# Last steps of the early output chunks moved to the score banks, and a residual load moved ahead of the norm rows

### Which function is being tuned?

```python
# first block: pooling mixer, then layer norm
y = pool_mixer(x, pool_w_in, pool_w_grp, pool_scale, pool_w_out)
h = layer_norm(2 ** 0.25 * x + y, ln_g, ln_b)
for i in range(2):                                  # layer 0 and layer 1
    shift, scale, gate = split(silu(c) @ w_ada[i] + b_ada[i])
    u = h * (1 + scale) + shift                     # uc likewise for the context
    q, k, v, g = split(u @ w_in)                    # 16 heads of 64
    o = attention(q, k, v)                          # layer 0: |i-j| <= 128; layer 1: 8 x 16 window with bias
    y = (o * silu(g)) @ w_out                       # output projection, where the change acts
    h = layer_norm_2(4 ** 0.25 * h + gate * y, ln_g_2[i], ln_b_2[i])
```

### What does the change do?

The kind "r" chunks leave the row of chunks that take turns in `pj`. They become `LAST`, one per score bank 0 to 3, counted by a semaphore of their own, `last_done`; VectorE reads them from the score banks. In both layers those of the first output tile run between the seven steps and the last step of the third tile's chunk, those of the second tile behind it. In layer 1 the loads of the third and fourth tile's residual are issued when the last logits are done, ahead of the loads of the norm's rows, which still wait for the last gated output.

```diff
--- before.py
+++ after.py
@@ -132,10 +132,15 @@
 
     early, first = ((0, 2), (0, 1))[layer], ((0, 2), (0,))[layer]
     row = [("p", o, n, o, 0, KT - 1) for o in range(2) for n in early] + [("o", 2, n, 2, 0, KT) for n in first]
-    row += [("r", o, n, o, KT - 1, 1) for o in range(2) for n in early] + [("o", 2, 1, 2, 0, KT)]
+    row += [("o", 2, 1, 2, 0, KT)]
     row += [("o", o, n, o, 0, KT) for o in range(3, KT) for n in first]
     row += [("o", o, 1, KT + i, 0, KT) for i, o in enumerate(OUT_AGAIN[layer])]
     return [Chunk(index + i, kind, o, n, unit + u, *ALL_CHUNKS[n], k0, steps) for i, (kind, o, n, u, k0, steps) in enumerate(row)]
+
+
+def last_steps(layer):
+
+    return [c._replace(index=4 * layer + i, kind="r", k0=KT - 1, steps=1) for i, c in enumerate(EARLY[layer])]
 
 
 A_CHUNK = GROUPS * L1_CHUNKS
@@ -146,6 +151,9 @@
 BO_CHUNKS = out_chunks(1, BO_UNIT, BO_CHUNK)
 STAGES, OUTS = (A_STAGES, B_STAGES), (AO_CHUNKS, BO_CHUNKS)
 EARLY = tuple([c for c in row if c.kind == "p"] for row in OUTS)
+LAST = tuple(last_steps(layer) for layer in range(2))
+
+LAST_END = {c.unit: c.index + 1 for row in LAST for c in row}
 AGAIN = tuple(row[-len(again):] for row, again in zip(OUTS, OUT_AGAIN))
 
 RES = tuple([[c for c in row if c.kind == "o" and c.unit == u] for u in sorted({c.unit for c in row if c.kind == "o"})]
@@ -419,6 +427,7 @@
     w_loaded = [sem(f"w_loaded{n}") for n in range(W_SLOTS)]
     w_hi_done, w_split = sem("w_hi_done"), sem("w_split")
     ada_loaded, ada_done = sem("ada_loaded"), sem("ada_done")
+    last_done = sem("last_done")
     pj_done, pj_free = sem("pj_done"), [sem("pj_free0"), sem("pj_free1")]
     const_loaded, ctx_loaded = sem("const_loaded"), sem("ctx_loaded")
     x_loaded = [sem(f"x_loaded{k}") for k in range(KT)]
@@ -533,6 +542,8 @@
 
             if n >= W_SLOTS:
                 sp.wait_ge(pj_done, UNIT_END[n - W_SLOTS])
+            if n - W_SLOTS in LAST_END:
+                sp.wait_ge(last_done, LAST_END[n - W_SLOTS])
             slot = n % W_SLOTS
             sp.dma_start(w_raw[:, slot, :], a["weights"][UNIT_SRC[n]]).then_inc(w_loaded[slot], 16)
 
@@ -609,6 +620,10 @@
             sp.wait_ge(logit_done, STEP0[layer] + 2 * PAIRS * TILES[layer])
             for n in range(2):
                 load_res(layer, n)
+            if layer == 1:
+                sp.wait_ge(gated, TILE0[1] + PAIRS * TILES[1])
+                for dst, src in ((g_row, "ln_g3"), (b_row, "ln_b3")):
+                    sp.dma_start(dst[:, :], bass.AP(tensor=a[src].tensor, offset=0, ap=[[0, P], [1, D]])).then_inc(rows_loaded, 16)
             for n in range(OUT_UNITS[layer]):
                 unit, done = (AO_UNIT, BO_UNIT)[layer] + n, n - 2
                 if unit + W_SLOTS < ALL_UNITS:
@@ -655,9 +670,6 @@
                 store_y(1, j)
         load_y(1)
         load_early(1)
-        sp.wait_ge(gated, TILE0[1] + PAIRS * TILES[1])
-        for dst, src in ((g_row, "ln_g3"), (b_row, "ln_b3")):
-            sp.dma_start(dst[:, :], bass.AP(tensor=a[src].tensor, offset=0, ap=[[0, P], [1, D]])).then_inc(rows_loaded, 16)
         load_out(1)
 
         for i in range(3, S // P - 1):
@@ -1103,6 +1115,14 @@
 
             pe.wait_ge(y_split, LOW_COUNT[0] * layer + KT - len(POOL_LOW[layer]) + [t0 for t0, _ in y_spans(layer)].index(c.t0))
 
+        def last_step(layer, c):
+
+            last_pair_there(layer, c)
+            consumed(pe, EARLY[layer][c.index % 4])
+            slot, w = c.unit % W_SLOTS, slice(c.k0 * P, (c.k0 + 1) * P)
+            product(bank(c.index % 4)[:, 0:c.tn], (w_hi[:, slot, w], w_lo[:, slot, w]),
+                    (u_hi[:, c.k0, c.t0:c.t0 + c.tn], u_lo[:, c.k0, c.t0:c.t0 + c.tn]), True, True).then_inc(last_done, 1)
+
         def output_projection(layer):
 
 
@@ -1110,9 +1130,13 @@
             third = OUTS[layer][n:n + (2, 1)[layer]]
             for c in third[1 - layer:]:
                 work(layer, [(c, 0, KT - 1)])
+            for c in LAST[layer][:2]:
+                last_step(layer, c)
             for c in third:
                 last_pair_there(layer, c)
                 work(layer, [(c, KT - 1, KT)])
+            for c in LAST[layer][2:]:
+                last_step(layer, c)
             for c in OUTS[layer][n + len(third):-len(AGAIN[layer])]:
                 last_pair_there(layer, c)
                 work(layer, [(c, 0, c.steps)])
@@ -1773,14 +1797,22 @@
                 place, count = RES_PLACE[c.index]
                 dve.wait_ge(res_loaded[place], count)
                 add = res[:, place, span]
+            g = ada[:, 24 * layer + 16 + o, c.n // 2:c.n // 2 + 1]
+            if c.kind == "r":
+                dve.wait_ge(last_done, c.index + 1)
+                dve.scalar_tensor_tensor(out, bank(c.index % 4)[:, 0:c.tn], g, add, ALU.mult, ALU.add)
+                return
             dve.wait_ge(pj_done, c.index + 1)
-            g = ada[:, 24 * layer + 16 + o, c.n // 2:c.n // 2 + 1]
             dve.scalar_tensor_tensor(out, pj[c.index % 2][:, 0:c.tn], g, add, ALU.mult, ALU.add).then_inc(pj_free[c.index % 2], 1)
 
         def output_sums(layer):
 
             dve.wait_ge(y_split, sum(LOW_COUNT[:layer + 1]))
-            for c in OUTS[layer][len(EARLY[layer]):-len(AGAIN[layer])]:
+            n = len(EARLY[layer])
+            third = OUTS[layer][n:n + (2, 1)[layer]]
+            for c in LAST[layer][:2] + third + LAST[layer][2:]:
+                residual_sum(layer, c)
+            for c in OUTS[layer][n + len(third):-len(AGAIN[layer])]:
                 residual_sum(layer, c)
             for i, c in enumerate(AGAIN[layer]):
                 if layer == 0 and i:
```

### What did one profiled run look like?

How to read it: one execution, slowest core, us unless ns; L and a number is a source line. 1 busy time by engine, 2 the same in 40 slices (tenths; PEclk the granted TensorE clock), 3 DMA queues, 4 the chain that set the end, 5 groups by cost and what they waited for, 6 DMA issues and landing times.

```text
span 2092.3 us, 36612 instructions
## 1 busy us (share of the span) xinstructions
PE 2003.7 (96%) x14756; PEld 1661.7 (79%) x14756; DVE 1096.5 (52%) x2218; ACT 823.1 (39%) x1592; POOL 818.8 (39%) x586
## 2 busy tenths in 40 slices
PE   7999999999998999999999999899999999999896
PEld 6888888888887788888887788778888888887774
DVE  5456467667755655555666525533343344344625
ACT  4100100101136465666666503535545545545501
POOL 3333323333356423212222345554354354354446
PEclk9999999999999999999999899999999999999998
DMA  4322322332224110100112233301111111112143
GB/s 161 132 93 91 111 91 81 111 101 71 91 91 148 45 34 21 44 31 28 34 34 83 80 106 104 110 30 51 57 35 51 52 41 51 51 41 74 59 138 123
DMA packets 48469, 155.99 MB, mean 75 GB/s; under 512 B 5296, under 2 KB 8240, under 8 KB 48176
## 3 DMA queue, kind: packets, MB, share of 16 engines
q1 hardware_dynamic: 47296, 152.40, 21.9%
q10 hardware_dynamic: 1008, 1.27, 0.2%
HBM read 132.94 MB, written 20.71 MB: 73 GB/s over the span
## 4 chain that ended last, share of the span: by engine, by line
PE 63%; DVE 4%; POOL 3%; issue 2%; ACT 1%; DMA 1%; DVEq 0%; SPq 0%; POOLq 0%
PE psum L840 15%; PE psum L841 14%; PE psum L842 14%; PE psum L1014 8%; PE psum L975 7%; PE psum L991 5%; POOL w_lo L680 1%; DMA w_raw<-weights_in 1%; PE psum L941 1%; PE psum L849 1%; POOL act_buf L692 1%; POOL rstd L703 0%; DVE logits L1652 0%; ACT logits L1267 0%; POOL w_hi L678 0%
## 5 line engine op out<-in xcount | busy, mean ns | idle before, releaser
L840 PE MATMUL psum<-u_hi,w_hi 128*128 128x512 f32 (+1 forms) x1440 | 546.5, 380 | 11.6 <-POOL w_lo L680 6.3
L678 POOL CAST w_hi<-w_raw 128x1024 fp32r<-128x1024 f32 x140 | 155.8, 1113 | 973.6 <-DMA w_raw<-weights_in 973.5
L841 PE MATMUL psum<-u_lo,w_hi 128*128 128x512 f32 (+1 forms) x1440 | 527.1, 366 | 0.0
L842 PE MATMUL psum<-u_hi,w_lo 128*128 128x512 f32 (+1 forms) x1440 | 526.6, 366 | 0.0
L680 POOL TENSOR_TENSOR w_lo<-w_raw,w_hi 128x1024 fp32r<-128x1024 f32 x140 | 350.3, 2502 | 11.2
L840 PEld LDWEIGHTS psum<-u_hi,w_hi 128*128 128x128 f32 x1440 | 273.7, 190 | 65.5 <-issue 14.1
L842 PEld LDWEIGHTS psum<-u_hi,w_lo 128*128 128x128 f32 x1440 | 274.0, 190 | 45.4
L841 PEld LDWEIGHTS psum<-u_lo,w_hi 128*128 128x128 f32 x1440 | 274.4, 191 | 38.8
L1267 ACT ACTIVATE logits<-logits,neg_max 128x640 f32<-128x640 f32 (+2 forms) x288 | 226.1, 785 | 64.8 <-DVE neg_max L1652 63.7
L1285 ACT ACTIVATE prob_t<-psum 128x320 f32<-128x320 f32 (+1 forms) x288 | 119.1, 414 | 328.7 <-PE psum L991 328.7
L1276 ACT ACTIVATE logits<-logits,row_rec 128x640 f32<-128x640 f32 (+1 forms) x288 | 217.8, 770 | 0.0
(11 more groups left out here) (149 smaller groups left out, 3018.6 us busy)
## 6 DMA issues: line engine op xcount, KB each, us to landing
w_raw<-weights_in SPq DMA_DIRECT2D x140, 512.0 KB, 3.5
w_ada<-w_ada_in SPq DMA_DIRECT2D x48, 512.0 KB, 3.5
residual<-act_buf SPq DMA_DIRECT2D x4, 2048.0 KB, 7.3
tab<-bias_tab_in SPq DMA_DIRECT2D x16, 496.5 KB
res<-residual SPq DMA_DIRECT2D x26, 256.0 KB, 3.5
act_buf<-x_t_in SPq DMA_DIRECT2D x8, 512.0 KB, 13.3
staged<-a_y SPq DMA_DIRECT2D x6, 640.0 KB, 2.9
y_all<-staged SPq DMA_DIRECT2D x6, 640.0 KB, 8.9
```

The costliest lines, as they stand in the source:

```text
L678: pool.tensor_copy(w_hi[:, slot, :], w_raw[:, slot, :]).then_inc(w_hi_done, 1)
L840: pe.matmul(out, wh, xh, start=first, stop=False)
L841: pe.matmul(out, wh, xl, start=False, stop=False)
L842: return pe.matmul(out, wl, xh, start=False, stop=last)
```

### How long did it take before?

| | before |
|---|---|
| time, median of 3 runs | 2092.91 us (2092.69 to 2093.26) |
| the profiled execution's own time | 2094.13 us |
| its span | 2092.3 us |
| TensorE matmuls busy | 2003.7 us (96%), 14756 instructions |
| VectorE, ScalarE, GpSimd busy | 52%, 39%, 39% |
| chain that ended last, TensorE's share | 63% |
| mean granted TensorE clock over the span | 0.983 |
| granted clock, 1330 to 1980 us (layer 1's attention) | 0.99 |
| granted clock, 2005 to 2050 us (layer 1's projection) | 1.00 |

### What happened to the run time?

Change in run time: -0.41%.

| | before | changed |
|---|---|---|
| time, median of 20 executions each, side by side | 2093.2 us | 2084.35 us |
| lowest and highest | 2089.74, 2096.34 | 2080.27, 2090.69 |
| ratio changed to before | | 0.9959, 95% interval 0.9953 to 0.9966 |
| span of the profiled execution | 2092.3 us | 2084.1 us |
| mean granted TensorE clock in it | 0.983 | 0.986 |

The ratio makes 8.6 us (0.0041 x 2093.2; the interval 7.1 to 9.8), against 5.8 us forecast.

What follows compares the result with a forecast made beforehand. TensorE was taken to set the end, idling for late pj banks in both output projections. Savings of 3.45 us and 2.35 us summed to 5.8 us, giving 2087.1 us; with a few tenths of loss, 2087.3 us, range 2085.8 to 2090.0 us.

Steps and rivals of the forecast that it cites:

- TensorE sets the end, and the time of its waits comes back whole: Both output projections: TensorE idles because the two pj banks come free late; the change removes those waits and no arithmetic.
- The next whole chunk starts 2.35 us sooner in layer 0 and 3.45 us sooner in layer 1: Output projections: next whole chunk near 1210.2 instead of 1212.55 us in layer 0, 2001.20 instead of 2004.65 in layer 1.
- The fourth tile's weights come just in time, with 0.3 us to spare: Layer 1's projection: weight load issued near 1999.3 us, ready near 2006.4, needed near 2006.7; a few tenths of loss allowed.
- Outside the two projections nothing changes, so 5.8 us come off the 2092.91 us of before: Whole kernel: only the projections' waits were counted, 5.8 us saved, giving 2087.1 us.
- the sum: Savings in the two output projections: 3.45 us in layer 1 and 2.35 us in layer 0, together 5.8 us.
- The named way to a slower kernel: Layer 1's attention, 650 us: clock 0.98 instead of 0.99 loses 6.6 us, about 2093.8 us; slower by over 0.2%: 0.04.

Runs made afterwards that it cites:

- repeated comparison: The changed kernel, unaltered, run again beside the kernel before on the same chip: 2084.17 us against 2092.09 us, ratio 0.9965 (0.9953 to 0.9977).

### Why was the prediction wrong in its size, and right in its mechanism?

The main cause of the gain is what was forecast: TensorE no longer waits for PSUM banks in the two output projections. Before, the last steps of the first two output tiles took turns in two banks with the other chunks, so TensorE waited 0.5 to 0.7 us for VectorE's sums in layer 0, and in layer 1 once for 2.76 us, as the third tile's bank was held until its residual had landed. Of the 8.20 us between the two profiled executions, those two stretches give 2.29 + 3.57 = 5.9 us; the forecast was 2.35 + 3.45 = 5.8. Each half alone gave its share: with only layer 0 changed the kernel took 0.9989 of the time before (2.3 us, interval 0.2 to 4.4) and its trace gained 2.41 us in layer 0's projection; with only layer 1 changed, banks and order of the loads both, it took 0.9982 (3.8 us, interval 1.5 to 6.1) and its trace gained 3.54 us in layer 1's.

- *TensorE sets the end, and the time of its waits comes back whole.* Right. Behind each projection the traces keep what they gained: from 1273 to 1318 us the distance to the trace of before moves by 0.14 us at most, and from layer 1's projection to the end by 0.01 us.
- *The next whole chunk starts 2.35 us sooner in layer 0 and 3.45 us sooner in layer 1.* Right: 2.34 us and 5.75 - 2.27 = 3.48 us in the timelines.
- *The fourth tile's weights come just in time, with 0.3 us to spare, since the first tile's last steps go first and free their slot.* Right in number: the split ended at 2001.79 us and TensorE began at 2002.10. How thin that is was shown with the residual loads back behind the norm rows: the weights landed 1.1 us later and TensorE waited 0.79 us for their split. What the order of the steps is worth alone was not tried.
- *Outside the two projections nothing changes, so 5.8 us come off the 2092.91 us of before.* This step failed: the sum put everything else at nothing, and the measured 2084.35 us lie 1.5 us below the lowest time of the range, 2085.8 to 2090.0 us. The clock was thought of only as a way to a slower kernel, and the 2092.91 us were a median of three executions within 0.6 us of each other. In 20 executions before ranged over 6.6 us and the changed kernel over 10.4. In the traces the granted clock falls to 1.2 GHz for some microseconds at the same places of the program, near 650, 700 (not in the kernel with the new order of the loads alone), 1150, 1360 and 1940 us, and for how long differs from execution to execution. Up to 1195 us, where no edit acts, the profiled changed kernel was already 1.7 us ahead, while in a second trace of the same kernel it was 1.2 us behind.

How much of the measured 8.6 us is then the change? Over all 120 executions with a recorded mean clock, a straight line for the clock with a level of its own for each kernel and comparison leaves a scatter of 1.2 us, and 0.001 of clock goes with 1.2 us of time. At a clock of 0.985 it puts before at 2091.5 and 2091.7 us (28 and 16 executions) and the changed kernel at 2085.5 and 2085.4 us (20 and 6): 5.9 to 6.3 us apart. The same line gives 3.6 us for layer 0 alone, 3.4 for layer 1 alone and 2.6 for the new order of the loads alone, where the traces show 2.4, 3.5 and 2.4 in the projections, so it is good to about 1 us. In the first comparison before had a median of 2093.2 us, in the two later ones 2091.8 and 2092.1; the clocks of those first 20 executions are not recorded (the profiled one, at 0.983 and 2094.13 us, is not among them), so that the excess came from their clock is argued, not shown. The repeated comparison, 7.3 us with an interval of 4.8 to 9.8, holds both 5.9 and 8.6 us.

Two small gains outside the sum were missed:

- Behind the wait for the residual the clock fell to 1.2 GHz for some 3.4 us in two of the three traces that have that wait (not in the first one, on which the forecast rests), and in none of the five without it (the window of 5 us at 0.66 is 3.4 us at 0.50 and the rest at 1.00). Both times layer 1's projection took 0.7 us more than in the first trace. Two in three of 0.7 us is an estimate of 0.5 us of further gain; three traces with the wait are few for it.
- Inside layer 1's attention, 1382 to 1933 us, the four kernels with layer 0 changed gained a further 0.2 to 0.45 us, the others lost or gained 0.15 at most. Of that, 0.33 to 0.38 us come in one step near 1684 us, where VectorE takes an attention output sooner and TensorE's weight load no longer waits 0.28 us for it. It follows layer 0's edit in all eight traces; why VectorE is sooner there stays open.

With them the change is worth some 6.7 us by estimate (5.9 + 0.5 + 0.35), which the interval of the repeated comparison holds and that of the first, 7.1 to 9.8 us, just does not. The remaining 2 us of the first comparison I put down to the clock, unproven.

The named way to a slower kernel, a clock 0.01 lower through layer 1's attention, did not happen. The clock did move the profiled pair, in the other direction and elsewhere: the stretches in which it dips give 2.0 of the 8.20 us between them, more than either term of the sum was off. The Trainium skill ("TensorE: Matmul & The Clock Gate", section "What's actually happening") says that the array's clock has only a full and a half rate, set by how busy it has been of late; the low stretches are at 0.50 where a window lies wholly in one (1155 to 1165 us of the kernel before), and TensorE idled part of the time in them and ahead of them (busy 4.02, 3.51 and 3.67 us of each 5 from 1150 us), so the traces agree; in the first trace of before, though, an idle time of 2.76 us had no low stretch behind it.

### What carries over to other kernels?

A step that waits only because two accumulation banks take turns is cheap to free when other banks lie idle: count how many chunks are done before the first can be read out, and give each its own. The two cures for one wait do not add: in layer 1 the new order of the loads alone gave 2.4 us, the banks alone 2.5 and both 3.6, so each gives about half less once the other is there. Before giving a range, look at how much the same kernel moves between executions and where its clock dips; three executions that agree do not tell it, and here 6 us of gain had to be read against a scatter of 7 to 10 us.

### What was unexpected of the hardware?

- The granted clock fell to 1.2 GHz in the middle of dense matmul work, right behind one idle time of 2.40 us (or 2.23 us, with only layer 0 changed), and did not behind one of 2.76 us in the first trace of before.
- Behind a stretch of some 3.4 us at 1.2 GHz layer 1's projection was 0.7 us longer than in the first trace of before, though the wait ahead of it was 0.4 to 0.5 us shorter (2.40 and 2.23 us against 2.76). The stretch itself so cost an estimated 1.0 to 1.2 us. The Trainium skill ("TensorE: Matmul & The Clock Gate", section "Terms") puts the penalty near the low time times one less the rate, an estimate of 1.7 us. The measurement decides for less here; that part of the low time fell on gaps that TensorE waits out in any case is argued, not shown.
- With three 256 KB residual loads and the two norm rows ahead of it, a 512 KB weight load took 4.54 us from its issue to GpSimd's first use, against 3.43 us without the residual loads.
